# Own stage and last rows: the last product of each column tile signals for itself instead of a drain of TensorE

### What is the reference?

```python
h = modulate_2(rmsnorm(x, norm_mix[l]), shift_m, scale_m)
proj = h @ w_in[l]
y_pool = pool_mixer(proj[..., :s_z], pool_w[l], pool_b[l], pool_scale[l])
y_ssd = ssd_mixer(proj[..., s_z:s_xbc], proj[..., s_xbc:s_dt], proj[..., s_dt:], ...)
y = jnp.concatenate([y_pool, y_ssd], axis=-1) @ w_out[l]
x = x + gate_m[:, None, :] * y
h = modulate_2(rmsnorm(x, norm_ffn[l]), shift_f, scale_f)
y = peer(h, w_query[l], sub_keys1[l], sub_keys2[l], expert_down[l], expert_up[l])
x = x + gate_f[:, None, :] * y
return rmsnorm(x, norm_final)

def peer(h, ...):                       # h: T x D
    q = (hf @ w_query).reshape(T, PEER_HEADS, 2, D_KEY // 2)
    ...                                 # scores against two key sets, top 16 of pairs -> idx, gates
    u = expert_down[ib]
    act = jax.nn.gelu(jnp.einsum("td,thkd->thk", hb, u), approximate=False)
    v = expert_up[ib]
    return jnp.einsum("thk,thkd->td", gb * act, v)
```

### What was edited?

The drains behind the banks of the own stage and behind the last rows go. The last product of a bank signals the bank; the last product of each of the other column tiles signals too (a new semaphore `column_tiles`, or the semaphore that already freed the weight unit), and each reader waits for those as well (`other_tiles_done`). Banks of `wout2` that were signalled in pairs are now signalled one by one. Two semaphores of the last rows are merged into others.

```diff
+        COLUMN_TILES = (("pool_in", 1), ("c_in", 1), ("z_in0", 2), ("z_in1", 2), ("wout2_0", 3), ("ssq_ssd", 3),
+                        ("wout2_2", 3),
+                        ("query0", TILE_HEADS), ("shift_rows", 2), ("query1", 2), ("query2", 2), ("query3", 2),
+                        ("peer", TILE_HEADS - 1))
...
+        def other_tiles_done(eng, name):
+
+            if name in TILES_AT:
+                eng.wait_ge(sem("column_tiles"), TILES_AT[name])
+            if name in THIRD_UNIT:
+                eng.wait_ge(*own_unit_used(THIRD_UNIT[name]))
...
             for z in range(2):
+                other_tiles_done(act, f"z_in{z}")
                 A.free(nc.scalar.copy(z_rows[:, z * HALF:(z + 1) * HALF], A.bank()))
...
                 dve.wait_ge(a_ready, at + 1)
+                other_tiles_done(dve, f"wout2_{2 + z}")
                 V.tensor_tensor(half_at, psA[:, at % BANKS, :], half_at, ALU.add).then_inc(a_drained, 1)
...
-                    if z == per_unit - 1 and k < (KC // 2 if beside else KC - 1):
+                    if k == KC - 1 and not beside:
+                        A.full(last)
+                    elif z == per_unit - 1 and k < (KC // 2 if beside else KC - 1):
                         last.then_inc(sem("own_used"), 1)
+                    elif k >= KC - tiles:
+                        last.then_inc(sem("column_tiles"), 1)
...
-                if not beside:
-                    A.full(pe.drain())
...
-                    if z == 1 and k < MIXC - 1:
+                    if first > 0 and k == first + TILE_HEADS - 1:
+                        A.full(last)
+                    elif z == 1:
                         last.then_inc(sem("own_used"), 1)
+                    elif first > 0:
+                        last.then_inc(sem("column_tiles"), 1)
...
-            Dr.full(pe.drain())
+                if q < P - OWN:
+                    last.then_inc(sem("column_tiles"), 1)
+            Dr.full(last)
             wout2_half(TILE_HEADS, 1)
-            pe.drain().then_inc(a_ready, 2)
             pe.wait_ge(d_drained, D_AT["pool"] + 1)
             for z in range(2):
                 wout2_half(KC, z)
-                A.full(pe.drain())
...
             shift_row_products(shift_bank, range(KC // 2, KC))
-            pe.drain().then_inc(a_ready, 2)
...
-                    last.then_inc(sem("up_used"), 1)
-            pe.drain().then_inc(a_ready, 2)
+                        if tile == PAIR_TILES - 1 and k == TOPK - 1:
+                            A.full(last)
+                        elif z == 1:
+                            last.then_inc(sem("up_used"), 1)
+                        elif tile == PAIR_TILES - 1 and k >= TOPK - TILE_HEADS:
+                            last.then_inc(sem("column_tiles"), 1)
```

More of the change, by code:

```diff
@@ L588, in ends_group @@
             if OWN_FIRST["wout"] <= u < OWN_FIRST["query"]:
-                return u == OWN_FIRST["query"] - 1
+                return u in (OWN_FIRST["wout"] + KC - 1, OWN_FIRST["query"] - 1)
             first = OWN_FIRST["z" if u < OWN_FIRST["wout"] else "query"]
@@ L601, in own_unit_used @@
             if u < OWN_FIRST["query"]:
-                return a_ready, A_AT["wout2"] + 4
+                return a_ready, A_AT["wout2"] + (2 if u == OWN_FIRST["wout"] + KC - 1 else 4)
             return a_ready, A_AT["query"] + (u - OWN_FIRST["query"]) // GROUP_UNITS + 1
@@ L609, in own_source @@
             return u
+        COLUMN_TILES = (("pool_in", 1), ("c_in", 1), ("z_in0", 2), ("z_in1", 2), ("wout2_0", 3), ("ssq_ssd", 3),
+                        ("wout2_2", 3),
+                        ("query0", TILE_HEADS), ("shift_rows", 2), ("query1", 2), ("query2", 2), ("query3", 2),
+                        ("peer", TILE_HEADS - 1))
+        TILES_AT = {name: at + dict(COLUMN_TILES)[name] for name, at in starts(COLUMN_TILES).items()}
+        THIRD_UNIT = {"z_in0": OWN_FIRST["z"] + 2, "z_in1": OWN_FIRST["z"] + GROUP_UNITS + 2,
+                      "wout2_1": OWN_FIRST["wout"] + KC - 2, "wout2_3": OWN_FIRST["query"] - 2,
+                      "shift_rows": OWN_FIRST["query"] + 2}
+        THIRD_UNIT |= {f"query{g}": OWN_FIRST["query"] + g * GROUP_UNITS + 2 for g in (1, 2, 3)}
+        def other_tiles_done(eng, name):
[3 more added lines that the diff above has]
+                eng.wait_ge(*own_unit_used(THIRD_UNIT[name]))
         slot_full = [sem(f"slot_full{s}") for s in range(PEER_SLOTS)]
@@ L1195, in _ @@
             nc.scalar.activation(ssd_w, ssd_w, ACT.Exp).then_inc(sem("ssd_exp"), 1)
+            other_tiles_done(act, "pool_in")
             A.free(nc.scalar.copy(pool_rows, A.bank()))
+            other_tiles_done(act, "c_in")
             A.free(nc.scalar.copy(c_rows, A.bank()[:, 0:C_WIDTH]))
@@ L1213, in _ @@
             act.wait_ge(d_ready, D_AT["ssq_ssd"] + 1)
+            other_tiles_done(act, "ssq_ssd")
             nc.scalar.activation(inverse_rows_of[:, 0:1], psD[:, D_AT["ssq_ssd"] % BANKS, 0:1], ACT.Sqrt,
@@ L1217, in _ @@
             for z in range(2):
+                other_tiles_done(act, f"wout2_{z}")
                 A.free(nc.scalar.activation(wout_rows[:, z * HALF:(z + 1) * HALF], A.bank(), ACT.Identity,
@@ L1225, in _ @@
             A.free(nc.scalar.activation(root, A.bank()[:, 0:OWN], ACT.Sqrt, bias=eps[:, 0:1], scale=1.0 / D))
+            other_tiles_done(act, "shift_rows")
             A.free(nc.scalar.copy(shift_rows, A.bank()))
@@ L1230, in _ @@
             for g in range(1, QUERY_UNITS // GROUP_UNITS):
+                other_tiles_done(act, f"query{g}")
                 A.free(nc.scalar.copy(q_rows[g], A.bank()))
@@ L1254, in _ @@
             A.count.n += 1
-            act.wait_ge(a_ready, A_AT["peer"] + 2)
+            act.wait_ge(a_ready, A_AT["peer"] + 1)
+            other_tiles_done(act, "peer")
             for part_ in (slice(0, HALF // 2), slice(HALF // 2, HALF)):
@@ L1259, in _ @@
             for part_of in range(2):
-                act.wait_ge(sem("x_final"), part_of + 1)
+                act.wait_ge(sem("x_mixed"), 2 + part_of + 1)
                 nc.scalar.activation(final_squared[:, chunks_of(part_of), :].rearrange("p (h c) n -> p h c n", h=2),
-                                     in_turn(x_final, part_of), ACT.Square).then_inc(sem("final_squared"), 1)
+                                     in_turn(x_final, part_of), ACT.Square).then_inc(sem("own_squared"), 1)
             A.count.n += 1
@@ L1875, in _ @@
             dve.wait_ge(a_ready, A_AT["query"] + 1)
+            other_tiles_done(dve, "query0")
             V.scalar_tensor_tensor(out=q_rows[0], in0=psA[:, A_AT["query"] % BANKS, :], scalar=inverse_of_row,
@@ L1994, in _ @@
             dve.wait_ge(a_ready, A_AT["peer"] + 2)
+            dve.wait_ge(sem("up_used"), PAIR_TILES * TOPK - 1)
             for part_ in (slice(0, HALF // 2), slice(HALF // 2, HALF)):
@@ L2002, in _ @@
                                         ALU.mult), settle=True)
-                V.tensor_tensor(x_part, x_part, in_turn(x_own, part_of), ALU.add).then_inc(sem("x_final"), 1)
-                dve.wait_ge(sem("x_final"), part_of + 1)
+                V.tensor_tensor(x_part, x_part, in_turn(x_own, part_of), ALU.add).then_inc(sem("x_mixed"), 1)
+                dve.wait_ge(sem("x_mixed"), 2 + part_of + 1)
                 own(V.tensor_tensor(in_turn(x_final_gained, part_of), x_part,
                                     in_turn(col("norm_final", 0, KC), part_of, 0), ALU.mult))
-                dve.wait_ge(sem("final_squared"), part_of + 1)
+                dve.wait_ge(sem("own_squared"), 2 + part_of + 1)
                 V.tensor_reduce(final_half_sums[:, part_of, :],
@@ L2439, in shift_row_products @@
                         last.then_inc(sem("own_used"), 1)
+                    elif k == KC - 1:
+                        last.then_inc(a_ready, 2)
+                    elif k >= KC - TILE_HEADS:
+                        last.then_inc(sem("column_tiles"), 1)
             def turned(bank, rows, n, total):
```

### Where does the old version spend its time?

The page is one execution under the profiler, slowest core; times in us unless marked ns, Lnnn a source line. Parts: engine busy times, 40 slices in busy tenths (PEclk is TensorE's granted clock), DMA queues, the critical chain, the costliest instruction groups (busy, mean ns, idle before and its releaser), DMA issues.

```text
span 648.8 us, 10592 instructions; the slowest of 8 cores (639.2 to 648.8 us)
## 1 busy us (share of the span) xinstructions
PE 533.3 (82%) x3956; PEld 455.5 (70%) x3956; DVE 488.1 (75%) x1022; ACT 302.7 (47%) x592; POOL 256.3 (40%) x214
## 2 busy tenths in 40 slices
PE   4898999999989999999999999999998840310765
PEld 1666899889989989999999999998954320000002
DVE  6888989999879998888888877759974488556002
ACT  5566666978666556555555544456641220100100
POOL 2460686876889900000000000036800058888600
PEclk9999999999999999999999999989998985575898
DMA  8999696787779978999999999799898859999980
GB/s 260 320 335 315 220 289 195 229 291 252 231 235 318 297 227 273 318 326 318 322 321 315 307 331 327 251 275 328 288 293 279 272 162 313 324 305 324 328 296 31
DMA packets 50325, 182.30 MB, mean 281 GB/s; under 512 B 5721, under 2 KB 6105, under 8 KB 50146
## 3 DMA queue, kind: packets, MB, share of 16 engines
q1 hardware_dynamic: 41058, 148.06, 71.1%
q0 software_dynamic: 9216, 33.56, 16.1%
HBM read 181.47 MB, written 0.13 MB: 280 GB/s over the span
## 4 chain that ended last, share of the span: by engine, by line
PE 51%; DVE 16%; DMA 12%; POOL 10%; issue 5%; SPq 3%; ACT 2%; POOLq 0%; PEldq 0%; DVEq 0%; PEld 0%; ACTq 0%
PE psD L2044 9%; PE psD L2047 9%; PE psD L2048 9%; POOL arena L884 8%; DMA arena<-tok 5%; PE psA L2044 5%; PE psA L2048 5%; PE psA L2047 5%; DMA arena<-expert_up,expert_ids 4%; DVE arena L1290 3%; POOL w_lo L860 2%; PE psA L2421 2%; DMA arena<-expert_down,expert_ids 2%; DMA raw<-xbc 1%; DVE arena L1887 1%
## 5 line engine op out<-in xcount | busy, mean ns | idle before, releaser
L860 POOL TENSOR_TENSOR w_lo<-raw,w_hi 128x512 fp32r<-128x512 f32 x112 | 162.6, 1481 | 264.1 <-ACT w_hi L924 263.8
L924 ACT CAST w_hi<-raw 128x512 fp32r<-128x512 f32 x260 | 158.5, 621 | 143.0 <-PE psD L2044 89.9
L1303 DVE TENSOR_TENSOR w_lo<-raw,w_hi 128x512 fp32r<-128x512 f32 x148 | 100.7, 691 | 33.5 <-ACT w_hi L924 32.6
L1290 DVE SCALAR_TENSOR_TENSOR arena<-arena 128x1024 f32<-128x1024 f32 x87 | 115.3, 1330 | 3.2 <-DMA arena<-ada 2.4
L2044 PE MATMUL psD<-h_hi,w_hi 128*128 128x256 f32 x368 | 104.9, 285 | 4.1 <-POOL w_lo L860 3.5
L2047 PE MATMUL psD<-h_lo,w_hi 128*128 128x256 f32 x368 | 104.1, 283 | 0.0
L2048 PE MATMUL psD<-h_hi,w_lo 128*128 128x256 f32 x368 | 104.1, 283 | 0.0
L2573 PE MATMUL psA<-arena 128*32 128x512 f32 x128 | 34.6, 726 | 78.3 <-DMA arena<-expert_up,expert_ids 42.8
L2044 PE MATMUL psA<-h_hi,w_hi 128*128 128x256 f32 x336 | 96.9, 288 | 0.5 <-POOL w_lo L860 0.3
L2047 PE MATMUL psA<-h_lo,w_hi 128*128 128x256 f32 x336 | 95.0, 283 | 0.0
L2048 PE MATMUL psA<-h_hi,w_lo 128*128 128x256 f32 x336 | 95.0, 283 | 0.0
(11 more groups left out here) (414 smaller groups left out, 1069.2 us busy)
## 6 DMA issues: line engine op xcount, KB each, us to landing
arena<-ada SPq DMA_DIRECT2D x96, 512.0 KB, 6.8
raw<-gateup SPq DMA_DIRECT2D x44, 512.0 KB, 6.4
arena<-own_units SPq DMA_DIRECT2D x30, 512.0 KB, 10.7
raw<-feat SPq DMA_DIRECT2D x28, 512.0 KB, 5.3
raw<-down SPq DMA_DIRECT2D x22, 512.0 KB, 6.7
base_slots<-own_units SPq DMA_DIRECT2D x12, 512.0 KB, 9.2
raw<-xbc SPq DMA_DIRECT2D x10, 512.0 KB, 8.3
raw<-tok SPq DMA_DIRECT2D x8, 512.0 KB, 13.9
```

Source lines behind the costliest of these rows:

```text
L860: nc.gpsimd.tensor_tensor(w_lo[:, s * HALF:(s + 1) * HALF], raw_half(n), w_hi[:, s * HALF:(s + 1) * HALF].bitcast(F32), ALU.subtract).then ...
L924: nc.scalar.copy(w_hi[:, n % SLOTS * HALF:(n % SLOTS + 1) * HALF], raw_half(n)).then_inc(hi_ready, 1)
L1290: V.scalar_tensor_tensor(out=block, in0=block, scalar=1.0, in1=c_row[:, which, :] if c is None else c, op0=ALU.mult, op1=ALU.mult, accum_o ...
L1303: V.tensor_tensor(w_lo[:, w], raw_half(n), w_hi[:, w].bitcast(F32), ALU.subtract).then_inc(lo_ready, 1)
```

### What were the times without the change?

| what | value |
|---|---|
| time before, median of 3 | 645.61 us (645.29 to 646.98) |
| the profiled execution: its own time, and its span | 650.56 us, 648.8 us (core 7, the slowest; cores 639.2 to 648.8) |
| busy: PE, DVE, ACT, POOL | 82%, 75%, 47%, 40% of the span |
| first gather of expert rows (POOL L884) starts | 523.99 us |
| last gather is issued, last rows land, the span ends | 612.55, 639.2, 648.8 us |
| idle TensorE on the chain behind four further drained banks (at 477.28, 479.78, 514.18 and 516.49 us) | 0.24, 0.24, 0.39, 0.28 us |
| last bank pair: products start, modelled end, its readers start | 639.20, 640.25, 640.35 us |
| HBM traffic in the slices from 535 to 632 us | 305 to 328 GB/s |

### What was expected?

The own stage was taken as latency-bound, one engine at a time, mostly TensorE; closing gaps of 2.07 + 1.15 = 3.22 us gives 645.61 - 3.22 = 642.4 us, range 640.4 to 644.6 us.

### Faster or slower?

Change in run time: -0.64%.

The changed kernel takes 641.88 us (median of 12 runs, 639.54 to 645.24) against 645.88 us for the kernel before in the same rounds (643.25 to 649.66): 4.0 us less, ratio 0.9936, 95% interval 0.9912 to 0.996. In one later set of runs the chip held two cores of one die at a lower clock under every kernel, so there cores 0 to 3 are compared.

A forecast was written before the change was run, and what follows sets the result against it.

The forecast's parts named there:

- The main cause: Own stage, about 473 to 524 us: TensorE idles behind drained banks with nothing shown holding it; the change should close 3.22 us.
- the output projection: Idle gaps of TensorE behind the drained banks of the output projection: 0.41, 0.44, 0.36 and 0.42 us, to be closed.
- such an overlap: Column tiles of neighbouring banks overlapping once drains go: allowed for as a little more gain, with no figure.
- The other gaps: Own stage: 0.44 us behind the second z bank, and four more gaps on the chain, 0.24, 0.24, 0.39 and 0.28 us.
- The readers: Readers of the banks gain little: they start about 0.10 us after the modelled end; further waits are mostly met by then.
- The last drain: Behind the expert sums: worth 0.1 us at most, as readers already start at 640.35 against a modelled end of 640.25 us.
- The earlier gathers: From the first gather on, a fixed amount of data at 305 to 328 GB/s: nearly all the gain reaches the end.
- The rival: Gaps belong to the next weight load and stay; some 14 readers pay about 0.1 us: 647.0 us, no separate chance given.

### Why was the prediction right on the whole, and where it fell short?

- **The main cause** is what was forecast: the drains themselves. Putting bare drains back into the changed kernel, with all new signals and waits kept, takes the stretch from the first row product to the first gather from 42.44 to 46.67 us (46.42 us in the kernel before), and in one set of runs the mean span of four undisturbed cores from 636.5 to 641.4 us (641.8 us before).
- **The size.** Forecast were 3.22 us; the median fell by 4.0 us, and a core without other stalls gained 3.98 us up to the first gather. The interval of the ratio, 0.9912 to 0.996, means 2.6 to 5.7 us and holds both figures, so the time alone could not tell them apart. That the median meets the 3.98 us so closely is in part luck, since most cores of either kernel also lose time to stops of TensorE or to a lower granted clock, for which the sum had no term. The mis-sized term is the output projection, 0.41 + 0.44 + 0.36 + 0.42 = 1.63 us in the sum. It measured 7.63 - 5.24 = 2.39 us. The sum counted idle time from the modelled end of one bank to the start of the next. But without a drain the next group of four column tiles starts before the group ahead has ended: groups of 0.6 us follow each other every 0.43 us. The prediction allowed for a little more from such an overlap, but gave it no price. A drain takes that overlap as well, so it costs the change in start-to-start distance, 1.51 to 0.87, 1.42 to 0.85 and 1.48 to 0.86 us for three of the four, or 0.57 to 0.64 us each instead of gaps of 0.36 to 0.44 us. The fourth, ahead of the first of these banks, cost 0.62 - 0.06 = 0.56 us from the start of the sum of squares.
- **The other gaps**, 0.24 + 0.24 + 0.44 + 0.39 + 0.28 = 1.59 us in the sum, measured 15.39 - 14.55 = 0.84 us up to the state-space sums and 11.76 - 11.02 = 0.74 us from the turning to the key scores: 1.58 us. That this meets the sum is luck in part: the 0.44 us behind the second z bank were read on core 7, and on core 4, where the 1.58 us were measured, that gap was 0.29 us, so that its five gaps make 1.44 us. The true cost is over the gaps here too, but by 0.14 us only. Behind these banks products of another kind follow, and in the changed kernel they start 0.07 us ahead of the modelled end at most, so little overlap was there to be lost.
- **The readers** were said to gain little, with further waits mostly met by then. They even lose a little: the copy of the second z bank started 0.12 us after the modelled end (485.94 against 483.90 + 1.92 us) and now starts 0.22 us after it (485.16 against 483.02 + 1.92 us). All new signals and waits together cost 46.67 - 46.42 = 0.25 us on the chain, seen where the drains were put back beside them. The Trainium skill, "TensorE: Matmul & The Clock Gate", section "The cost: per-tile semaphore tail", says that increments by several tiles follow one another, some 26 ns each; an estimate from that page is 3 x 26 = 79 ns a bank for four signals in place of one. The 0.10 us by which the z copy comes later agrees with it in size. The page also says that one increment on the last tile is sound, since products end in program order; no run here leaves out the other signals.
- **The last drain** was put at 0.1 us at most. From the start of the last expert products to the first product on their sum it was 640.87 - 639.20 = 1.67 us on core 7 before and is 626.24 - 624.64 = 1.60 us on core 4 after: 0.07 us.
- **The earlier gathers** were to pass the gain on, as the stretch behind the first gather has a fixed amount to move. From the first gather to the first product on the expert sums it took 113.2 us on average of eight cores before, 112.5 us after, and 111.9 us with all drains put back into the changed kernel, in one profile each: its length does not follow the start, so the gain reached the end. (The traffic of 305 to 328 GB/s holds for the slices up to 616 us; the slice from there to 632 us has 296 GB/s.)
- **The rival**, that the gaps belong to the next weight load and stay while the readers pay, fell: once the drain is gone, the gap between banks is gone too.
- That a drain costs by emptying the engine, and little as an instruction, was shown by doubling each drain of the own stage in the kernel before: 0.77 to 1.02 us more for nine on the chain, or 0.09 to 0.11 us each, against 0.56 to 0.64 us for the first of the two between banks of the output projection. The Trainium skill, "TensorE: Matmul & The Clock Gate", section "Step-by-step: what each phase is for", says that the pipe drain of one product overlaps the fill of the next, so that a stream of products does not pay it. The trace agrees: on core 4 after the change the bank behind the sum of squares starts at 493.38 us, 0.16 us ahead of the modelled end at 493.32 + 0.22 us.

### What carries over to other kernels?

Where a drain is there only to tell a reader that a bank is done, let the products signal, one for each column tile: TensorE then goes on with the next bank at once, which here was worth 0.56 to 0.64 us for each drain between banks of 128x32 by 512 products. Price a drain by the distance between the starts of the work on either side, with and without it, not by the idle gap, which leaves out the overlap that is lost. It pays in a stretch where TensorE carries the chain and what follows has a fixed length; the drain behind the last bank, where TensorE has nothing to go on with, was worth 0.07 us.

Look at the granted clock once the gaps are closed. Where the drains of the output projection were gone, it fell to 0.81 on some cores, which took back 1.7 us on a core without other stalls (next section). With only these four drains put back the time was 0.9933 of the kernel before, against 0.9936 for the changed kernel: the 2.56 us that they cost on a core at full clock do not show in the time, though the intervals (0.9887 to 0.9979 and 0.9912 to 0.996) could still hide them.

### What was not expected of the hardware?

The two profiles that were compared first differ by 10.5 us in span, and much of it is not the change. In the kernel before, TensorE stands still for 1.2 to 2.9 us in the middle of the eight pooled products on five of eight cores. Timeline of TensorE on core 0 before:

```profile
491.17 0.50 PE L2408 MATMUL psD<-arena 128*128 128x32 f32 x3
494.55 1.06 PE L2408 MATMUL psD<-arena 128*128 128x32 f32 x5 [2.89 <-issue]
...
497.41 1.06 PE L2490 MATMUL psA<-arena 128*32 128x512 f32 x1
...
498.27 0.92 PE L2490 MATMUL psA<-arena 128*32 128x512 f32 x1
...
499.02 0.59 PE L2490 MATMUL psA<-arena 128*32 128x512 f32 x1
...
499.45 0.59 PE L2490 MATMUL psA<-arena 128*32 128x512 f32 x1
```

Windows of the same core: TensorE idle, then the eight products that follow (us, busy times, granted clock, DMA).

```profile
491.70:494.50 2.80, 0.00 (x0) 0.00 (x0) 1.77 (x4) 1.59 (x3) 0.00 (x0) 0.57 0.99 341
494.60:497.40 2.80, 2.80 (x13) 2.59 (x12) 1.22 (x5) 0.00 (x0) 0.00 (x0) 0.50 0.21 83
```

The stop itself takes 2.89 us. The mean granted clock in it is 0.57, and behind it 0.50, that is 1.2 GHz of 2.4: the first groups of the output projection are 0.86 us apart, and 0.43 us apart behind that. On cores 1, 5 and 7 of the changed kernel the clock falls to 0.50 at about the same place without a stop, and their stretch to the first gather is 44.05 to 44.08 us instead of 42.44.

What the engine waits for is hinted at by the queue named "instruction". On core 0 before, one transfer of 16 KB on it runs from 492.34 to 493.29 us, inside the stop (queue, packets, MB, share of 16 engines, from 491.2 to 494.6 us):

```profile
q8 instruction: 1, 0.02, 1.7%
```

All eight profiles together hold seven stops of over 1 us: five before, one in the second profile with all drains back, and one in the changed kernel with the other drains of the own stage put back. Each time such a transfer lands 0.2 to 2.2 us after the first pooled product, and TensorE goes on 1.2 to 1.6 us after the landing. Where the transfer landed 0.8 us or more ahead of the first pooled product, no core stopped. So the stop looks like a wait for the next instructions; no run moved that transfer, so this is argued and not shown. All seven stops are in kernels with drains behind the z banks, on 7 of 40 traced cores, and none is on the 24 traced cores without these drains; a part of the drains in them is neither shown nor excluded.

The change also came with a cost that the prediction does not have. On cores 2 and 3 of the changed kernel the granted clock falls from 1.00 to 0.81 at about 500 us, at the end of the output projection, whose banks now follow each other without a gap. It is not back at 1.00 up to the last products. Core 3 after, a bank of sixteen products, and a window (us, busy times, granted clock, DMA):

```profile
507.82 2.53 PE L2449 MATMUL psA<-arena,own_map 128*32 128x512 f32 x16
```

```profile
508.00:512.00 4.00, 4.00 (x32) 2.38 (x25) 1.64 (x3) 1.17 (x2) 0.00 (x0) 0.81 0.99 328
```

The same bank on core 4 after, at a granted clock of 1.00:

```profile
503.74 1.92 PE L2449 MATMUL psA<-arena,own_map 128*32 128x512 f32 x16
```

Core 3 has no other stall, and its stretch to the first gather is 44.16 us instead of the 42.44 us of core 4: 1.7 us of the gain are lost there. Behind the output projection such a clock stands in all three profiles of kernels without its drains, on 2 cores of eight, on 4 for some 3 us, and on 6, and in none of the five profiles of kernels with them. In nine of the 12 runs of the changed kernel one to three pairs of cores have a mean granted clock of 0.91 to 0.92 over the whole run, where the others have 0.93 to 0.94; their spans are 638.7 us on average, those of the other cores 635.9 us. That closing the gaps brings the lower clock fits all eight profiles; why it comes on some cores only, and whether one pause in place of four would avoid it, was not tried.
